# Two LayerNorms split by token tile, with weight and offset applied in the evacuation; a last projection placed ahead of the second LayerNorm; gate/up weights of the experts issued ahead of down weights

## The chip, the cores and the metric

The kernel runs on one core of one Trainium2 chip. The time is the device time of one execution in microseconds (us), and lower is better.

## What is computed

Two blocks follow each other on 256 tokens of width 1024, all in float32. The first (attention, convolutional feed-forward, sliding-window attention, feed-forward) is untouched by the change. The second is this, cut to what matters here:

```
h = _gdn_mixer(x, ...)                                        # gated delta rule, ends in a 2048 -> 1024 projection
x = _layernorm(ALPHA * x + h, ln_g[0], ln_b[0])               # LayerNorm 1
h = _hier_moe(x, w_group, b_group, w_router, b_router, w_gate, w_up, w_down)
x = _layernorm(ALPHA * x + h, ln_g[1], ln_b[1])               # LayerNorm 2
x = x + sigmoid(x @ pe_w_gate) * (p @ pe_w_proj)              # last gate (1024 -> 1024) and projection (256 -> 1024)

def _layernorm(t, g, b): (t - mean) * rsqrt(var + 1e-5) * g + b
def _hier_moe: one group of four, in it the best two of eight experts, each expert:
    (silu(x @ w_gate) * (x @ w_up) * weight) @ w_down         # 32 experts, 1024 -> 256 -> 1024
```

## The kernel before, in words

Five engines run programs written out by hand and meet at semaphores. SyncE issues the weight transfers; no scheduler orders anything. The 256 tokens stand as two tiles of 128 (`t` is 0 or 1). `xres` holds the running sum, `hT` its transpose (features on partitions), `acc` and `wb` are four PSUM banks each.

**LayerNorm** (`layernorm(c, ...)`, lines 1594 and 2031, and the loop at line 2317 on GpSimd). VectorE adds the mixer's or the experts' output to `xres` for tile 0 (line 2039), takes statistics (2043, 2044), does the same for tile 1, and only then ScalarE takes one root over both tiles (1597). VectorE subtracts the mean and multiplies by the weight vector for tile 1 (2054) and tile 0 (2056), ScalarE scales tile 1 (1599), GpSimd adds the offset to tile 1 (2321), VectorE scales and offsets tile 0 (2058). When both tiles are whole, TensorE transposes 16 blocks (`transpose_res`, 920), VectorE and ScalarE copy them into `hT` (1843, 1458), and the next product starts when all copies are done: the router's logits (1185) after LayerNorm 1, the last gate (1339) after LayerNorm 2. After the logits VectorE picks experts (`route`, from 2069; its first operation on them is line 2073), counts tokens per expert, and turns out the lists with which tokens are gathered (`gather`, 1215).

**Experts** (`routed`, line 1220 and its counterparts at 1631 and 2151). The 32 experts go in 16 pairs; a pair holds up to 64 tokens for each of its two experts. Pair j uses slot j % 2 of the two weight slots of `W` (gate and up weights, four transfers of 1024 KB) and of `wd_even`/`wd_odd` (down weights, two transfers of 1024 KB). TensorE's order is written out by hand. In each turn j of the loop it does: `up(j+1)` (line 1231), `turn(j)` (transposes of the activated rows, 1240), `spread(j)` (line 1246: a product that spreads each expert's combine weights and places over 64 partitions, from which VectorE makes the scatter matrix `sel_out` in 2163 and 2166), `scatter(j-1)` (1256, adds the pair's output to the tokens' rows in `acc`) and `down(j)` (1270). ScalarE copies the turned rows (1640) and half of the output (1649), VectorE the other half (2173). SyncE's loop (`routed_later`, line 667) is, for j from 0:

```python
sp.wait_ge(r_up, j + 1)          # up(j) has ended: its slot of W is free
rfront(j + 2, s)                 # gate and up weights, four transfers (L636)
sp.wait_ge(r_down, 2 * j + 2)    # down(j) has ended
rdown(j + 2, s)                  # down weights, two transfers (L642)
```

SyncE's program is strictly in order, so `rfront(j+3)` stands behind `rdown(j+2)` and its wait.

**Tail.** After the last scatter TensorE transposes the inputs `p` (1329), ScalarE copies them (`pT`, 1684), and after LayerNorm 2 TensorE does for each of the four half tiles 16 records for the gate (1339) and 4 for the projection (1343); ScalarE takes the sigmoid per tile (1688), VectorE multiplies (2225) and adds (2226), SyncE writes the tile out.

Of the kernel before, what the change touches and what calls it, by code (L numbers as in the profile page):

```python
# [30 lines left out]
ALU = mybir.AluOpType  # L31
# [3 lines left out]
P = 128  # L35
T = 256
TT = T // P
D = 1024
# [117 lines left out]
def build(nc, a, consts, comb_dram, out):  # L156
    ctx = ExitStack()
    with ctx:
# [81 lines left out]

        sel_in = work.take(TT, SLOTS)
        xg = work.take(2, KT, 2 * CAP)
        sgr = work.take(2, HID)
        aS = work.take(2, HID)
        aR = work.take(2, 2 * CAP)
        yR = work.take(D)
        sel_out = work.take(2, T)
# [57 lines left out]
        lrs = sb("lrs", [P, TT])  # L305
        lg = sb("lg", [P, TT, 36])
# [14 lines left out]
        combT = sb("combT", [EXPERTS, 2, T])  # L321
        pt_in = sb("pt_in", [P, TT, 2 * P])
        pT = sb("pT", [P, 2, T])
        acc = ctx.enter_context(nc.psum_tensor("acc", [P, 4, 512], F32))
# [14 lines left out]
        s_colT, s_cols = sem("cols_transposed"), sem("cols_ready")  # L339
        s_ang, s_sin = sem("angles_ready"), sem("sines_ready")  # L340
# [70 lines left out]
        for g in ffn:  # L411
# [36 lines left out]
        s_added, s_lnroot, s_lnvar = sem("ln_input_ready"), sem("ln_root"), sem("ln_var")  # L448
        s_small = sem("small_weights_in")

        rt_pe, rt_dve, rt_act = sem("router_tensor"), sem("router_vector"), sem("router_scalar")
        RT_LOGITS, RT_COUNTED, RT_TRANSPOSED = 1, 2, 3
# [3 lines left out]
        (r_sel, r_gath, r_xa, r_xd, r_wa, r_wd, r_up, r_silu, r_act, r_turned, r_aR, r_down, r_rows, r_selout,  # L456
# [3 lines left out]
                                         "act", "act_transposed", "aR_ready", "down", "rows_spread", "sel_out_ready",  # L460
# [5 lines left out]
        ple_pe, ple_act, s_wpe = (sem(f"ple_{n}") for n in ("tensor", "scalar", "weights_in"))  # L466
# [42 lines left out]
        def _(sp):  # L509
# [142 lines left out]
            def ple_proj():  # L652
                sp.dma_start(view(1, 0, (2, D)), a["pe_w_proj_2"][0].rearrange("(k p) n -> p k n", p=P))\
                    .then_inc(s_wpe, 16)
# [8 lines left out]
            sp.dma_start(comb_dram, combT[:]).then_inc(s_comb_out, 16)  # L663
# [17 lines left out]
            with sp.If(sp.value_load(most_i[0:1, 0:1]) < CAP + 1):  # L681
                in_pairs(sp, PAIRS - 2, routed_later)
                sp.wait_ge(r_up, PAIRS - 1)
                for half in range(2):
                    ple_gate(half)
                sp.wait_ge(r_up, PAIRS)
                ple_proj()
# [1694 lines left out]
```

## Time and profile before

| what | value |
|---|---|
| median of 3 runs | 1696.82 us (1695.87 to 1698.32) |
| the profiled execution's own time | 1694.57 us |
| its span, first to last instruction | 1692.8 us |
| TensorE matmul busy | 1528.6 us, 90% of the span |
| VectorE, ScalarE, GpSimd busy | 595.2, 381.7, 103.9 us |
| mean granted TensorE clock | 0.959 of full |
| read from HBM | 243.21 MB |

The profile is of one execution. Its rows count from the first instruction, and what lies between span and own time (1.8 us) is around the program. TensorE is busy nearly everywhere, but the share over the whole span says nothing on a stage: the part that the change touches begins at about 1311 us (LayerNorm 1), and there each stage has its own limit. A float32 matmul of 512 columns appears as two records, so `up` of 16 products is 32 records.

### The profile page before, as it was taken

The numbers are of one execution on the slowest core, as the hardware profiler recorded it, in microseconds if no ns is written. First come the engines' busy times: TensorE is split into PE (matmuls) and PEld (weight loads), VectorE is DVE, ScalarE is ACT, GpSimd is POOL, SyncE is SP. The second block draws the span as 40 slices with busy tenths as digits, with TensorE's granted clock in tenths as the row PEclk, the third lists the DMA queues.
The fourth block names the chain that finished last, engine by engine and source line by source line (L and its number), as shares of the span: only waits on it lengthen the run. The fifth ranks groups of instructions, "written<-read, shape, count | busy, mean of one in ns | idle before, by whom it ended". The sixth has DMA issues, their size and how long they took to land.

```text
span 1692.8 us, 24977 instructions
## 1 busy us (share of the span) xinstructions
PE 1528.6 (90%) x10000; PEld 1025.6 (61%) x10005; DVE 595.2 (35%) x1322; ACT 381.7 (23%) x801; POOL 103.9 (6%) x124
## 2 busy tenths in 40 slices
PE   6998999998996999997899999999789499989978
PEld 4554777775664877775678888788664443323323
DVE  2233322222333332232376566765640511111131
ACT  2222222222222222212222333223310111101110
POOL 1000000000000000000201221122100000000000
PEclk9999999999997999997899999999989699999989
DMA  8352444435404344435221122202202568998840
GB/s 235 100 148 87 147 157 158 156 127 136 109 29 149 125 149 149 149 99 174 75 76 27 51 76 76 76 7 95 101 2 100 225 248 346 377 362 355 351 171 25
DMA packets 149194, 245.63 MB, mean 145 GB/s; under 512 B 17066, under 2 KB 124194, under 8 KB 136818
## 3 DMA queue, kind: packets, MB, share of 16 engines
q1 hardware_dynamic: 147696, 241.78, 41.3%
q0 software_dynamic: 720, 2.28, 0.5%
q8 instruction: 69, 1.13, 0.3%
q10 hardware_dynamic: 690, 0.28, 0.1%
q14 instruction: 19, 0.16, 0.0%
HBM read 243.21 MB, written 1.11 MB: 144 GB/s over the span
## 4 chain that ended last, share of the span: by engine, by line
PE 79%; DMA 6%; DVE 6%; ACT 4%; issue 2%; SPq 1%; POOL 1%; ACTq 0%; POOLq 0%; DVEq 0%
PE wb L879 18%; PE acc L898 9%; PE wb L972 7%; DMA W<-in_experts_gate_up_dram 5%; PE wb L777 5%; PE wb L1231 4%; PE wb L977 4%; PE acc L855 3%; PE acc L1173 3%; PE acc L1073 2%; PE acc L1256 2%; PE wb L1270 2%; PE acc L1078 2%; PE acc L1065 2%; PE acc L1339 2%
## 5 line engine op out<-in xcount | busy, mean ns | idle before, releaser
L879 PE MATMUL wb<-hT,W 128*128 128x256 f32 x1408 | 308.0, 379 | 0.6 <-DVE hT L1737 0.6
L879 PEld LDWEIGHTS wb<-hT,W 128*128 128x128 f32 x1408 | 267.4, 190 | 45.1 <-issue 9.6
L898 PE MATMUL acc<-W,work 128*128 128x512 f32 x352 | 154.8, 592 | 2.1 <-DVE work L1825 2.1
L1231 PE MATMUL wb<-W,work 128*64 128x512 f32 x512 | 114.6, 600 | 18.6 <-DMA W<-in_experts_gate_up_dram 18.6
L972 PE MATMUL wb<-hT,W 128*128 128x256 f32 x512 | 122.5, 393 | 0.0
L898 PEld LDWEIGHTS acc<-W,work 128*128 128x128 f32 x352 | 66.7, 190 | 78.4 <-issue 77.3
L972 PEld LDWEIGHTS wb<-hT,W 128*128 128x128 f32 x512 | 97.5, 196 | 14.1
L1445 ACT ACTIVATE work<-work,cols 128x256 f32<-128x256 f32 x88 | 48.0, 592 | 218.3 <-DVE work L1805 218.2
L1231 PEld LDWEIGHTS wb<-W,work 128*64 128x64 f32 x512 | 39.9, 138 | 91.3 <-issue 91.2
L1805 DVE TENSOR_TENSOR work<-wb,work 128x512 f32<-128x512 f32 x44 | 30.4, 692 | 166.0 <-PE wb L879 155.8
L777 PE MATMUL wb<-W,hT 128*128 128x384 f32 x256 | 87.7, 492 | 1.1 <-DMA W<-in_w_qkv_a_dram 1.1
L1813 DVE SCALAR_TENSOR_TENSOR work<-work,cols 128x255 f32<-128x255 f32 x88 | 42.6, 484 | 80.5 <-ACT work L1445 73.7
L1885 DVE SCALAR_TENSOR_TENSOR mixer<-wb,cols,mixer 128x254 f32<-128x254 f32 (+1 forms) x128 | 61.5, 481 | 20.9 <-ACT mixer L1479 9.5
L777 PEld LDWEIGHTS wb<-W,hT 128*128 128x128 f32 x256 | 46.9, 190 | 33.0 <-issue 3.5
L977 PE MATMUL wb<-W,hT 128*128 128x256 f32 x256 | 62.9, 390 | 0.0
L855 PE MATMUL acc<-W,work 128*128 128x512 f32 x128 | 59.9, 617 | 2.4 <-ACT work L1430 2.4
L1256 PE MATMUL acc<-work 128*128 128x512 f32 x128 | 59.2, 605 | 0.0
L1173 PE MATMUL acc<-W,wide 128*128 128x512 f32 x128 | 55.4, 594 | 1.6 <-issue 0.9
L1065 PE MATMUL acc<-work 64*64 64x64 f32 x1280 | 51.0, 223 | 3.7 <-DVE work L1962 0.2
L2163 DVE TENSOR_SCALAR work<-wb,cst 128x256 f32<-128x256 f32 x16 | 7.7, 484 | 130.3 <-PE wb L1246 130.3
L1073 PE MATMUL acc<-work 64*64 64x64 f32 x1280 | 53.0, 222 | 0.0
L1073 PEld LDWEIGHTS acc<-work 64*64 64x64 f32 x1280 | 44.4, 136 | 11.6 <-DVE work L1950 7.0
(333 smaller groups left out, 1932.4 us busy)
## 6 DMA issues: line engine op xcount, KB each, us to landing
W<-in_experts_gate_up_dram SPq DMA_DIRECT2D x64, 1024.0 KB, 11.6
W<-in_w_up_dram SPq DMA_DIRECT2D x44, 1024.0 KB, 7.8
W<-in_w_down_dram SPq DMA_DIRECT2D x22, 1024.0 KB, 5.1
W<-in_gdn_w_in_dram SPq DMA_DIRECT2D x16, 1024.0 KB, 9.4
wide<-in_experts_down_dram SPq DMA_DIRECT2D x16, 1024.0 KB, 6.8
work<-in_experts_down_dram SPq DMA_DIRECT2D x16, 1024.0 KB, 7.1
W<-in_w_qkv_a_dram SPq DMA_DIRECT2D x24, 512.0 KB, 6.7
W<-in_gdn_w_in_dram SPq DMA_DIRECT2D x16, 512.0 KB, 5.2
```

Of the source, the lines that this page charges most:

```text
L777: ins = pe.matmul(wb[:, t, 0:384], hT[:, k, tok], w[:, k, :], start=k == 0, stop=k == KT - 1)
L855: ins = pe.matmul(all_acc[2 * t + n], oT[:, f, t * P:(t + 1) * P], w_o(l, s)[:, f, n * 512:(n + 1) * 512], start=False, stop=False, skip_g ...
L879: ins = pe.matmul(wb[:, bank, half * T:(half + 1) * T], w[:, kt, f * P:(f + 1) * P], hT[:, kt, :], start=kt == 0, stop=kt == KT - 1)
L898: ins = pe.matmul(all_acc[2 * t + n], aT[:, s, f, t * P:(t + 1) * P], w_down(s)[:, f, n * 512:(n + 1) * 512], start=False, stop=False, ski ...
L972: ins = pe.matmul(wb[:, tile // 2, tile % 2 * T:(tile % 2 + 1) * T], w[:, k, tile % 2 * P:(tile % 2 + 1) * P], hT[:, k, :], start=k == 0, ...
L977: ins = pe.matmul(wb[:, 2, t * T:(t + 1) * T], hT[:, k, t * P:(t + 1) * P], w_z(s)[:, k, :], start=k == 0, stop=k == KT - 1)
L1065: ins = pe.matmul(half_col(h, d, t, v), AM[h, d, t, v, h], XI[h, d, t, v, :], start=True, stop=True)
L1073: ins = pe.matmul(half_col(h, 2 + d, t, v), YI[h, d, t, v, :], GI[h, d, t, v, :], start=True, stop=True)
L1173: ins = pe.matmul(all_acc[2 * t + n], OT[:, f, t * P:(t + 1) * P], w_out(f // 8)[:, f % 8, n * 512:(n + 1) * 512], start=f == 0, stop=f == ...
L1231: ins = pe.matmul(wb[x * CAP:(x + 1) * CAP, s, :].rearrange("p (h c) -> p h c", h=2), xg[:, s, k, x * CAP:(x + 1) * CAP], w_both(s, x)[:, ...
L1256: ins = pe.matmul(all_acc[2 * t + h], sel_out[:, j % 2, t * P:(t + 1) * P], yR[:, h * 512:(h + 1) * 512], start=False, stop=False, skip_gr ...
L1885: ins = dve.scalar_tensor_tensor(c[:, dst], u[:, src], cols[:, row, bass.ds(tap_col(j, tile, i), 1)], c[:, dst], ALU.mult, ALU.add)
```

## The change

1. **LayerNorm by tile.** Tile 0 gets its own root and ScalarE normalises it alone (`Identity` with scale 1/std and bias `nmr` = -mean/std); tile 1 is normalised by one VectorE operation. TensorE transposes tile 0, then tile 1 (`transpose_hat`), before weight and offset. These are applied on the way out of PSUM, where features stand on partitions (`evac_hat`, with a small new table `lnc`), and the product after it waits for each pair of blocks apart (`hT_tile`). `xres` itself gets weight and offset afterwards: tile 0 in two GpSimd operations, tile 1 in two VectorE operations (`affine`), which stand between `evac_hat` and `route`.
2. **Scatter matrix.** `spread`, its table of places and the two VectorE operations on PSUM go. VectorE instead makes `weighed(j+2)` from SBUF (`weigh`, two operations), TensorE transposes it in `turn` (four transposes, not two), and ScalarE copies the whole bank (512 columns, not 256).
3. **Weights.** SyncE issues the gate and up weights of pair i+3 as soon as `up(i+1)` has ended, ahead of the down weights of pair i+2.
4. **Tail.** The projection's weights get their own place and are loaded first; its products run right after the experts, ahead of the transposes of LayerNorm 2, and ScalarE copies them to SBUF (`pj`). The last scatter goes by token tile and LayerNorm 2 may start on tile 0 when its half is done. The sigmoid, product and sum go by half tile.

The core of the diff:

```diff
+            def transpose_hat(c):
+                if c:
+                    pe.wait_ge(ple_act, 5)
+                for t in range(TT):
+                    if t:
+                        pe.wait_ge(s_hat, c + 1)
+                    else:
+                        pe.wait_ge(s_lnroot, 3 * c + 2)
...
-                act.activation(lrs[:], mv[:, :, 1], ACT.Sqrt, bias=const("lneps")).then_inc(s_lnroot, 1)
-                act.wait_ge(s_lnvar, 2 * c + 2)
-                act.activation(xres[:, 1, :], xres[:, 1, :], ACT.Copy, scale=lrs[:, 1:2]).then_inc(s_lnroot, 1)
+                act.wait_ge(s_lnvar, 3 * c + 1)
+                act.activation(lrs[:, 0:1], mv[:, 0, 1:2], ACT.Sqrt, bias=const("lneps")).then_inc(s_lnroot, 1)
+                act.wait_ge(s_lnvar, 3 * c + 2)
+                act.activation(xres[:, 0, :], xres[:, 0, :], ACT.Identity, bias=nmr[:], scale=lrs[:, 0:1])\
+                    .then_inc(s_lnroot, 1)
...
+            def evac_hat(c):
+                for b in (0, 2):
+                    dve.wait_ge(s_trn, 20 + 4 * c + b + 1)
+                    for k in (2 * b, 2 * b + 1):
+                        ins = dve.tensor_scalar(hT[:, k, :], wb[:, b, k % 2 * T:(k % 2 + 1) * T],
+                                                lnc[:, c, 0, k:k + 1], lnc[:, c, 1, k:k + 1], ALU.mult, ALU.add)
+                    ins.then_inc(s_hT, 1)
+            def affine(c):
...
+                link(dve.tensor_tensor(xres[:, 1, :], xres[:, 1, :], gain[:], ALU.mult))
+                dve.tensor_tensor(xres[:, 1, :], xres[:, 1, :], offset[:], ALU.add).then_inc(s_xres, 1)
...
-                pool.wait_ge(s_lnroot, 2 * c + 2)
-                pool.tensor_tensor(xres[:, 1, :], xres[:, 1, :], offset[:], ALU.add).then_inc(s_xres, 1)
+                pool.wait_ge(s_trn, 20 + 4 * c + 4)
+                pool.tensor_tensor(xres[:, 0, :], xres[:, 0, :], gain[:], ALU.mult).then_inc(pool_chain, 1)
+                pool.wait_ge(pool_chain, c + 1)
+                pool.tensor_tensor(xres[:, 0, :], xres[:, 0, :], offset[:], ALU.add).then_inc(s_xres, 1)
...
-            def routed_later(j, s, _more):
-                sp.wait_ge(r_up, j + 1)
-                rfront(j + 2, s)
-                sp.wait_ge(r_down, 2 * j + 2)
-                rdown(j + 2, s)
+            def routed_later(i, s, _more):
+                sp.wait_ge(r_up, i + 2)
+                rfront(i + 3, 1 - s)
+                sp.wait_ge(r_down, 2 * i + 2)
+                rdown(i + 2, s)
...
+            projected(0, 0)
+            layernorm(1)
+            for t, n in ((0, 1), (1, 0), (1, 1)):
+                projected(t, n)
+            evac_hat(1)
```

**SyncE, end of the experts' loop** (`W` are gate and up weights, `wide` and `work` the down weights of an even and an odd pair). Before:

```order
L636 DMA W<-in_experts_gate_up_dram 128x2048 [waits routed_up]
L636 DMA W<-in_experts_gate_up_dram 128x2048 x3
L642 DMA wide<-in_experts_down_dram 128x2048 [waits routed_down]
L642 DMA wide<-in_experts_down_dram 128x2048
L636 DMA W<-in_experts_gate_up_dram 128x2048 [waits routed_up]
L636 DMA W<-in_experts_gate_up_dram 128x2048 x3
L642 DMA work<-in_experts_down_dram 128x2048 [waits routed_down]
L642 DMA work<-in_experts_down_dram 128x2048
```

Changed:

```order
L645 DMA W<-in_experts_gate_up_dram 128x2048 [waits routed_up]
L645 DMA W<-in_experts_gate_up_dram 128x2048 x3
L651 DMA wide<-in_experts_down_dram 128x2048 [waits routed_down]
L651 DMA wide<-in_experts_down_dram 128x2048
L651 DMA work<-in_experts_down_dram 128x2048 [waits routed_down]
L651 DMA work<-in_experts_down_dram 128x2048
L662 DMA work<-in_pe_w_proj_dram 128x2x1024 [waits routed_up]
L657 DMA W<-in_pe_w_gate_dram 128x4x1024 x2
```

The last gate and up weights moved ahead of the down weights of the pair before them, and so at every pair: the first line here is pair 15 and stands ahead of pair 14's down weights (`wide`), behind which it stood.

**TensorE, one pair in the experts' loop.** Before:

```order
L1231 MATMUL wb<-W,work 64x512 x16
L1240 MATMUL wb<-cst,work 128x128 x2
L1246 MATMUL wb<-combT,cst 64x512 x2
L1256 MATMUL acc<-work 128x512 x4
L1270 MATMUL wb<-wide,work 64x512 x8
```

Changed:

```order
L1263 MATMUL wb<-W,work 64x512 x16
L1273 MATMUL wb<-cst,work 128x128 x2
L1275 MATMUL wb<-cst,work 128x128 x2
L1286 MATMUL acc<-work 128x512 x4
L1300 MATMUL wb<-wide,work 64x512 x8
```

The two products of line 1246 are gone, and two more transposes (line 1275) stand in their place.

**TensorE, the tail.** Before:

```order
L1329 MATMUL wb<-cst,pt_in 128x128 x4
L920 MATMUL wb<-cst,xres 128x128 x16
L1339 MATMUL acc<-W,hT 128x512 x8
L1343 MATMUL wb<-W,pT 128x512 x2
L1339 MATMUL acc<-W,hT 128x512 x8
```

Changed:

```order
L1352 UNCONDITIONAL_BRANCH
L1359 MATMUL wb<-cst,pt_in 128x128 x4
L1367 MATMUL wb<-work,pT 128x512 x8
L947 MATMUL wb<-cst,xres 128x128 x16
L1378 MATMUL acc<-W,hT 128x512 x32
```

The projection (1343, four times two products) moved as one block of eight ahead of the transposes of `xres`.

## Rows read from the trace of the kernel before

**Rows 1.** Busy time by stretch: length, engines (instructions), TensorE clock, DMA share, GB/s.

```profile
1400.00:1434.00 34.00, 31.03 (x126) 10.63 (x124) 4.71 (x10) 3.79 (x8) 0.00 (x0) 1.00 0.93 372
...
1634.00:1651.00 17.00, 4.77 (x22) 3.69 (x20) 10.95 (x14) 2.66 (x5) 3.39 (x1) 0.60 0.00 1
```

**Rows 2.** Longest waits of the experts (1360 to 1635): in total, times, longest.

```profile
PE wb L1231 <- DMA W<-in_experts_gate_up_dram: 18.6, 9, 4.8
```

**Rows 3.** Timeline of SyncE, pairs 14 and 15: start, us, instruction.

```profile
1588.23 0.80 SPq L642 DMA_DIRECT2D wide<-in_experts_down_dram  x2
1589.08 2.22 SPq L636 DMA_DIRECT2D W<-in_experts_gate_up_dram  x4
```

**Rows 4.** Timeline of TensorE in two pairs: start, us, line, [idle before].

```profile
1572.52 7.09 PE L1231 MATMUL wb<-W,work 128*64 128x512 f32 x32 [0.64 <-DMA W<-in_experts_gate_up_dram]
...
1590.65 7.09 PE L1231 MATMUL wb<-W,work 128*64 128x512 f32 x32 [2.47 <-DMA W<-in_experts_gate_up_dram]
1597.67 0.44 PE L1240 MATMUL wb<-cst,work 128*128 128x128 f32 x2
1598.04 1.07 PE L1246 MATMUL wb<-combT,cst 32*64 32x512 f32 x4
1599.05 3.70 PE L1256 MATMUL acc<-work 128*128 128x512 f32 x8
...
1606.16 7.04 PE L1231 MATMUL wb<-W,work 128*64 128x512 f32 x32
```

**Rows 5.** Busy time by stretch, transfers without a pause (columns as in rows 1).

```profile
1402.00:1414.00 12.00, 12.00 (x48) 3.89 (x44) 1.66 (x4) 1.89 (x4) 0.00 (x0) 1.00 1.01 425
```

**Rows 6.** First up of the experts (chain), and that of pair 3 (timeline).

```profile
1356.10 7.02 PE wb L1231 x32
...
1398.62 7.04 PE L1231 MATMUL wb<-W,work 128*64 128x512 f32 x32
```

**Rows 7.** LayerNorm 1: the chain that ended last, then the timeline.

```profile
1310.89 1.23 DVE xres L2039
1312.14 0.70 DVE bst L2043
...
1323.48 3.38 PE wb L920 x16
...
1316.80 0.29 ACT L1597 ACTIVATE lrs<-mv,cst 128x2 f32<-128x2 f32 x1 [9.90 <-DVE mv L2044]
...
1320.06 3.36 POOL L2321 TENSOR_TENSOR xres<-xres,offset 128x1024 f32<-128x1024 f32 x1 [98.71 <-ACT xres L1599]
...
1332.75 0.23 DVE L2073 TENSOR_TENSOR lg<-acc,br 128x72 f32<-128x72 f32 x1 [5.04 <-PE acc L1185]
```

**Rows 8.** Timeline of GpSimd, then VectorE, in the mixer.

```profile
1151.02 2.05 POOL L2277 TENSOR_TENSOR work<-work,gB 128x512 f32<-128x512 f32 x2 [31.90 <-ACT work L1536]
...
1147.64 0.69 DVE L1986 TENSOR_TENSOR work<-work,gK 128x512 f32<-128x512 f32 x1
...
1152.40 1.21 DVE L1993 TENSOR_TENSOR work<-work 128x512 f32<-128x512 f32 x1
```

**Rows 9.** Tail: the chain that ended last; then one group of instructions.

```profile
1634.54 1.23 DVE xres L2039
...
1651.56 7.10 PE acc L1339 x16
1658.67 1.72 PE wb L1343 x4
...
1686.17 1.03 ACT wide L1688
...
L1649 ACT ACTIVATE work<-wb 128x512 f32<-128x512 f32 x16 | 9.6, 597 | 81.6 <-PE wb L1270 81.6
```

**Rows 10.** A late up after a wait (timeline), and a stretch without waits.

```profile
1521.33 8.58 PE L1231 MATMUL wb<-W,work 128*64 128x512 f32 x32 [4.77 <-DMA W<-in_experts_gate_up_dram]
...
1360.00:1380.00 20.00, 20.00 (x110) 8.72 (x108) 3.47 (x7) 2.87 (x6) 0.00 (x0) 1.00 0.55 211
```

More of the change, by code:

```diff
@@ L239, in build @@
         work.again()
+        proj_at = work.at
         sel_in = work.take(TT, SLOTS)
+        work.take(D)
+        w_proj = work.mem[:, proj_at:proj_at + 2 * D].rearrange("p (k n) -> p k n", k=2)
         xg = work.take(2, KT, 2 * CAP)
@@ L244, in build @@
         aS = work.take(2, HID)
-        aR = work.take(2, 2 * CAP)
+        turned = work.take(2, 4 * P)
+        aR = [turned[:, s, 0:2 * P].rearrange("p (f c) -> p f c", f=2) for s in range(2)]
+        sel_out = [turned[:, s, 2 * P:4 * P] for s in range(2)]
         yR = work.take(D)
-        sel_out = work.take(2, T)
+        weighed = work.take(2, TT, 2, CAP)
         wd_odd = work.take(2, 2, D)
@@ L464, in build @@
         r_back = [sem(f"routed_back_loaded{s}") for s in range(2)]
-        ple_pe, ple_act, s_wpe = (sem(f"ple_{n}") for n in ("tensor", "scalar", "weights_in"))
+        ple_pe, ple_act, s_wpe, s_wproj = (sem(f"ple_{n}") for n in ("tensor", "scalar", "weights_in", "proj_in"))
         def view(s, unit, shape):
@@ L1325, in _ @@
                 feed(2, 6)
+                pe.wait_ge(r_scat, PAIRS)
+                pe.sem_inc(s_acc, 1)
             for k in range(2):
@@ L1332, in _ @@
             pe.wait_ge(ple_act, 1)
-            transpose_res(2, 7)
-            hT_plain(2)
-            pe.wait_ge(s_wpe, 48)
+            pe.wait_ge(s_wproj, 16)
+            for t in range(TT):
+                for n in range(2):
+                    for k in range(2):
+                        ins = pe.matmul(wb[:, 2 * t + n, :], pT[:, k, t * P:(t + 1) * P],
+                                        w_proj[:, k, n * 512:(n + 1) * 512], start=k == 0, stop=k == 1)
+                    ins.then_inc(ple_pe, 1)
+            transpose_hat(1)
             for t in range(TT):
@@ L2171, in routed @@
                             window(j + 2)
+                            weigh(j + 2)
                         dve.wait_ge(r_down, 2 * j + 2)
@@ L2216, in _ @@
             layernorm(0, s_mixed, 2, 12)
-            evac_plain(1)
+            evac_hat(0)
+            affine(0)
             route()
@@ L2220, in _ @@
             layernorm(1, r_scat, PAIRS, 14)
-            evac_plain(2)
+            evac_hat(1)
+            affine(1)
             for t in range(TT):
-                dve.wait_ge(ple_act, t + 2)
-                x2 = xn[:, t, :].rearrange("p (n c) -> p n c", n=2)
-                link(dve.tensor_tensor(x2, x2, wb[:, 2 * t:2 * t + 2, :], ALU.mult))
-                dve.tensor_tensor(xn[:, t, :], xn[:, t, :], xres[:, t, :], ALU.add).then_inc(s_xres, 1)
+                for n in range(2):
+                    dve.wait_ge(ple_act, 6 + 2 * t + n)
+                    if t == n == 0:
+                        dve.wait_ge(s_xres, 14)
+                    half = slice(n * 512, (n + 1) * 512)
+                    link(dve.tensor_tensor(xn[:, t, half], xn[:, t, half], pj[:, t, half], ALU.mult))
+                    dve.tensor_tensor(xn[:, t, half], xn[:, t, half], xres[:, t, half], ALU.add).then_inc(s_xres, 1)
         @block.gpsimd
@@ L2357, in laid_out @@
     rows["experts_gate_up"] = both.transpose(1, 3, 0, 2, 4).reshape(EXPERTS, P, 2, KT * HID)
+    both = _np.stack([_np.asarray(rows[f"ln_{n}_2"])[0] for n in "gb"], 1)
+    rows["ln_columns"] = both.reshape(2, 2, KT, P).transpose(3, 0, 1, 2)
     rows["experts_down"] = down.reshape(EXPERTS, 2, P, D).transpose(0, 2, 1, 3).reshape(EXPERTS, P, 2 * D)
```

217 lines of the change are left out of this document (121 added, 96 removed).

## The prediction

> **What bounds the kernel now.** I read the busy time by stretch first, because the change touches only the last fifth of the program. It has three parts: LayerNorm 1 with the router, the experts, and LayerNorm 2 with the tail. In the experts TensorE is busy 31.03 of 34 us while the transfers run at 0.93 of their capacity and 372 GB/s; around LayerNorm 2 it is busy 4.77 of 17 us, so there the end is set by the small operations of the other engines [rows 1]. The list of waits says what TensorE lacks in the experts: the gate and up weights, 9 times and 18.6 us in all [rows 2]. SyncE's timeline says why they are late. Pair 15's weights could go once `up(13)` has ended, at 1572.52 + 7.09 = 1579.6 [rows 4], but they are issued at 1589.08, right behind pair 14's down weights, which wait for `down(12)` [rows 3]. The queue runs dry meanwhile, though when it has work it moves 425 GB/s [rows 5].
>
> **The change, part by part.** The sum is made against the profiled execution (1694.57 us), which lies 2.25 us under the median of 1696.82.
>
> *Experts.* Before, from the first `up` at 1356.10 [rows 6] to the last scatter's end at 1634.5 [rows 9] it is 278.4 us. `up(3)` starts at 1398.62 [rows 6] and `up(15)` at 1606.16 [rows 4]: 207.5 us for 12 pairs, 17.3 each. I split the stage there.
> A pair whose weights are there takes 1606.16 - 1590.65 = 15.5 us [rows 4]. `spread` has 1599.05 - 1598.04 = 1.0 of it, the two transposes of `turn` 1598.04 - 1597.67 = 0.37. The change removes the first and adds two more transposes: 15.5 - 1.0 + 0.4 = 14.9 us.
> Can the transfers follow? A pair needs six transfers of 1024 KB, 6.29 MB, at 425 GB/s 14.8 us. So the two are nearly equal, and it depends on the lead. In the new order a pair's gate and up weights are issued 8 us before the down weights and 23 us before they are needed (two of `turn`, `scatter`, `down` at 7.9 and one `up` at 7.0); they take 4.19 MB / 425 = 9.9 us and some 1.6 from issue to first byte (an estimate), so they land 11.5 us early. If the rate were 403 (15.6 a pair), 12 pairs would use up 8.4 of that. Down weights stand behind them by up to 10 us, but are needed 26 us after issue. So I expect no wait: 12 x 14.9 = 178.8, **saves 28.7** (18.6 of waits, 7.7 of shorter pairs, the rest slow matmuls after a wait, below).
> Ahead of `up(3)` nothing waits for weights now. In pair 0 the copy of the turned rows, until now hidden by `spread`, lies open, since there is no scatter: 512 columns take 0.60 [rows 9], and nothing is won; in pair 1 0.6 is won. **Saves 0.5.** Behind `up(15)` stand two more `spread` and a wait for VectorE's copy of 0.4: 2 x 0.64 + 0.4, **saves 1.8.**
> Costs beside the path: the wider copy on ScalarE (0.60) lies beside `scatter` (3.7 [rows 4]). VectorE's two operations of `weigh` have four-dimensional operands and no row; the nearest, of 512 columns, is 0.69 [rows 8], so 1.4 at most, against a budget of 8 us of `turn` to `down`. If that cover were gone, `turn` would wait for it. I take zero.
>
> *LayerNorm 1.* Before, 21.9 us from the first addition (1310.89) to VectorE's first operation on the logits (1332.75) [rows 7]. After: tile 0's statistics end at 1313.8, root 0.3, then reciprocal and bias on VectorE behind tile 1's addition (1315.5), normalisation on ScalarE 1.2 to 1316.7; 8 transposes at half of 3.38 to 1318.5. Tile 1: statistics end at 1317.2 (its two of 0.70 start 0.4 later than before), root, then one VectorE operation of 1024 columns. It has no row; the addition of the same width takes 1.23 and is the upper bound, half of it the lower; I take 0.8. Transposes from 1318.6, the first evacuation done at 1320.2, the 32 records of the router (5.0, as between 1327.6 and 1332.7 now) end at 1325.3. That alone would save 7.4.
> But VectorE is not there yet. `affine` stands ahead of `route`: two operations with both operands in SBUF, at the same time as GpSimd's two. In the mixer such a VectorE operation took 1.21 where it takes 0.69, while GpSimd ran two until 1153.07: it ended 0.5 after them [rows 8]. And GpSimd's 1024 columns took 3.36 [rows 7] where two of 512 take 2.05 [rows 8], the first 1.2 of it beside VectorE's line 2058. So they take turns. GpSimd 1320.4 to 1322.5, VectorE to 1323.8, GpSimd to 1325.9, VectorE to 1327.1, two fills 0.7: first operation on the logits at 1327.8, 4.9 saved. With one small operation less in `route`, **saves 5.1**; 7.6 without the turns. The Trainium skill (SBUF — State Buffer, "Who interferes with whom") says that a VectorE instruction with two SBUF inputs and a GpSimd one that reads SBUF block each other for the whole instruction, whoever was first; by that rule it is the 5.1.
>
> *Tail.* From the last scatter's end, before: gate products start after 17.0 us (1651.56), take 34.6 with the projection's four blocks of 1.72, and from the first sigmoid of tile 1 (1686.17) 6.6 remain [rows 9]. After: input transposes to 1.3, their copy to 2.0, projection 6.9 to 8.9. ScalarE copies its first block (to 4.5), only then loads the root's table (1.3) and takes root 0 at 6.3, later than VectorE has statistics (1.2); tile 1's statistics stand behind the reciprocal and end at 8.5, tile 1 is normalised at 9.9. ScalarE's three copies end at 10.6, and TensorE transposes only then (`ple_act` 5): to 13.4, first evacuation and start of the gate at 13.6, **3.4 saved**. Gate alone: 34.6 - 6.9 = 27.7, **6.9 saved**. End by half tiles: sigmoid 0.6 for 1.0, two VectorE operations 0.7 for 1.2 each, **1.5 saved**. The affine operations lie beside the gate's first 6.9. The gate's weights (8.4 MB) are issued at `up(14)`'s end, some 26 us ahead, behind 3.1 MB: landed 2 us after the last scatter, needed 11 later.
>
> **Sum:** 28.7 + 0.5 + 1.8 + 5.1 + 3.4 + 6.9 + 1.5 = 47.9. Profile 1646.7, median **1648.9 us**. Bounds: a pair 14.8 to 15.3 (29.9 to 23.9), LayerNorm 1 4 to 8.5, tail 10 to 13: 40 to 54, so 1643 to 1657. That is this case's own range.
>
> **The rivals.**
> *Transfers become the bound* (0.10). The 425 GB/s are of 12 us; if 372 [rows 1] is all that holds over a stage, a pair takes 16.9, 12 pairs 202.9, and 24.1 of the gain goes: 1673. For it: demand and PE time differ by 0.1 us a pair. Against: the 372 contain the pauses. The Trainium skill (DMA: Bandwidth & Descriptors, "Where 436 GB/s comes from") says that the HBM side binds at about 358 GB/s for each core; by that a pair would take 17.6 and the time would be 1681. The 17.3 us a pair of now, pauses included, are 364 GB/s, so the trace disagrees.
> *The LayerNorms give nothing back* (0.05): ScalarE's queue, with the table's load and the copies, keeps the transposes as late as now, so the 5.1 and 3.4 go, and half of the projection's 6.9 comes out on the path: 1661. For it: root 0 waits 5 us behind a copy. Against: 3.4 us of GpSimd leave the chain in both.
> *Slower: the clock falls* (0.03). With no pause TensorE works 250 us on end. The one `up` that ran partly slow took 8.58 for 7.09 [rows 10], in a stretch where the granted clock was at its lower level of 1.2 GHz for 3.4 us: 0.44 lost per us. If sustained work halves the clock, the gain is gone from 109 us on; at 1.2 GHz through all 248 us it costs 109 and the time is 1758. For it: such load is new here. Against: in 20 us without any pause the clock stood at 1.00 [rows 10], and that slow `up` came behind 4.77 us of idleness.
> *The new order changes nothing* (0.01): the queue had other work anyway.
>
> **How the numbers follow.** Forecast 0.81, rivals 0.10, 0.05, 0.03, 0.01. A measurement tells 0.2% (3.4 us) from no change. All but the last two are faster by more: 0.96, same 0.01, slower 0.03. For the range, the forecast's 1643 to 1657 is widened upwards to the second rival's 1661.
>
> **What would show it.** No wait of TensorE for gate and up weights from pair 3 on, and `up` to `up` 14.9; transfers at 420 GB/s or more in stretches of 34 us. GpSimd's and VectorE's affine operations longer than alone, one after the other, and 17 us from first addition to logits. Gate products 13.6 us after the last scatter. Waits for weights with the transfer share at 1.00 would mean the first rival; granted clock at its lower level with TensorE busy, the third.

## The result, and the profile after

The changed kernel takes **1640.32 us** (median of 4 runs, 1638.83 to 1642.48). On the same chip the kernel before took 1697.57 (1695.87 to 1701.22). The ratio is 0.9662, 95% interval 0.9644 to 0.9679: faster. The forecast was 1648.9 with a range of 1643 to 1661, so the time lies 2.7 us below the range. The change gave back 57.3 us where 47.9 were expected.

The profiled execution took 1642.48 us, its span is 1640.7. In it the first addition of LayerNorm 1 starts at 1314.35, 3.46 us later than before [rows 7], though nothing ahead of it was changed. In the profiles of the experiments, where that part is untouched too, the addition starts anywhere between 1309.35 and 1314.31, and TensorE's first product between 9.91 and 11.51 without the one following the other; what moves them is open. So the two traces are compared from that addition to the end of the span: 381.9 us before, 326.35 after, 55.55 less. By parts:

| part | before | after | saved | forecast |
|---|---|---|---|---|
| LayerNorm 1 and route, first addition to the gather's first product | 34.73 | 29.53 | 5.2 | 5.1 |
| from there to `up(0)` | 10.41 | 9.62 | 0.8 | 0 |
| `up(0)` to `up(3)` | 42.59 | 41.95 | 0.6 | 0.5 |
| `up(3)` to `up(15)`, 12 pairs | 207.54 | 173.68 | **33.9** | **28.7** |
| `up(15)` to the last scatter's end | 28.34 | 25.89 | 2.4 | 1.8 |
| tail, to the span's end | 58.3 | 45.68 | 12.6 | 11.8 |

The busy time by stretch comes first. Columns as in rows 1; the last stretch is the tail.

```profile
1400.00:1434.00 34.00, 34.00 (x141) 12.40 (x138) 5.22 (x12) 5.38 (x11) 0.00 (x0) 1.00 0.99 400
1532.00:1566.00 34.00, 34.00 (x138) 12.40 (x136) 6.20 (x14) 5.38 (x11) 0.00 (x0) 1.00 1.01 420
1595.00:1612.00 17.00, 14.01 (x47) 7.11 (x47) 10.47 (x17) 9.07 (x15) 4.45 (x2) 1.00 0.00 1
```

TensorE is busy all 34 us where it was 31.03, and 14.01 of 17 in the tail where it was 4.77 [rows 1]. The list of waits has no wait of TensorE for a transfer any more in the experts [rows 2]. One pair in TensorE's timeline (the next `up`, in the last row, is cut off by the end of the window):

```profile
1453.34 7.04 PE L1263 MATMUL wb<-W,work 128*64 128x512 f32 x32
1460.31 0.44 PE L1273 MATMUL wb<-cst,work 128*128 128x128 f32 x2
1460.58 0.38 PE L1275 MATMUL wb<-cst,work 128*128 128x128 f32 x2
1460.80 3.60 PE L1286 MATMUL acc<-work 128*128 128x512 f32 x8
1464.33 3.65 PE L1300 MATMUL wb<-wide,work 128*64 128x512 f32 x16
1467.82 2.74 PE L1263 MATMUL wb<-W,work 128*64 128x512 f32 x12
```

`up` to `up` is 14.47 to 14.48 us in every pair from 3 on, where 14.9 was forecast. The four transposes take 1460.80 - 1460.31 = 0.49; the forecast had 0.74. The transfers are the other half of the reading. In the list of DMA issues (tile, count, KB, median us from issue to landing) the two rows are of 1400 to 1414 and of 1545 to 1560:

```profile
W<-in_experts_gate_up_dram SPq DMA_DIRECT2D x4, 1024.0 KB, 8.6
...
W<-in_experts_gate_up_dram SPq DMA_DIRECT2D x4, 1024.0 KB, 15.5
```

The queue falls behind TensorE all the way, by 6.9 us in ten pairs, and no wait shows it yet. The last of a pair's four transfers landed some 8 us before its `up` at pair 5 (issued at about 1404.6, 11.6 us to landing, `up(5)` at 1424.40), and about 1 us before it at pair 15 (about 1548.8, 19.2 us, `up(15)` at 1569.13). At 420 GB/s the 6.29 MB of a pair take 14.98 us, and a pair of TensorE takes 14.47.

LayerNorm 1, its timeline:

```profile
1314.35 1.22 DVE L2108 SCALAR_TENSOR_TENSOR xres<-xres,acc 128x1024 f32<-128x1024 f32 x1 [48.67 <-PE acc L1208]
...
1321.00 0.81 DVE L2122 TENSOR_SCALAR xres<-xres,mv,lrs 128x1024 f32<-128x1024 f32 x1
...
1323.65 4.56 PE L1221 MATMUL acc<-wr,hT 128*128 128x36 f32 x32
1323.68 2.35 POOL L2397 TENSOR_TENSOR xres<-xres,gain 128x1024 f32<-128x1024 f32 x1 [98.88 <-PE wb L947]
1324.42 2.70 DVE L1906 TENSOR_TENSOR xres<-xres,gain 128x1024 f32<-128x1024 f32 x1
...
1326.11 3.20 POOL L2399 TENSOR_TENSOR xres<-xres,offset 128x1024 f32<-128x1024 f32 x1
1327.15 3.25 DVE L1907 TENSOR_TENSOR xres<-xres,offset 128x1024 f32<-128x1024 f32 x1
...
1331.12 0.23 DVE L2137 TENSOR_TENSOR lg<-acc,br 128x72 f32<-128x72 f32 x1
```

From the first addition to the first operation on the logits it is 16.77 us (21.86 before [rows 7], forecast 17.0). The router's products end at 1328.2; VectorE comes 2.9 us later, since its two operations take 2.70 and 3.25, each ending about 1.1 us after GpSimd's: the turns of the forecast.

The tail, from the last scatter (the first row, of eight products, ends at 1595.02):

```profile
1591.31 3.71 PE L1286 MATMUL acc<-work 128*128 128x512 f32 x8
...
1597.23 7.13 PE L1367 MATMUL wb<-work,pT 128*128 128x512 f32 x16 [0.69 <-ACT pT L1728]
1599.26 0.60 ACT L1732 ACTIVATE W<-wb 128x512 f32<-128x512 f32 x1 [2.07 <-PE wb L1367]
1599.87 1.28 ACT L1638 ACT_TABLE_LOAD   x1
...
1605.36 1.97 PE L947 MATMUL wb<-cst,xres 128*128 128x128 f32 x16 [0.99 <-ACT W L1732]
...
1607.76 27.73 PE L1378 MATMUL acc<-W,hT 128*128 128x512 f32 x64 [0.44 <-DVE hT L1898]
...
1635.53 0.60 ACT L1742 ACTIVATE wide<-acc 128x512 f32<-128x512 f32 x1 [6.27 <-PE acc L1378]
```

The gate starts 12.74 us after the scatter (17.0 before [rows 9], forecast 13.6) and takes 27.73 alone. The transposes wait for ScalarE's copies, as their releaser says.

### The profile page after: what moved, and what is told of

The parts are those of the page before. It is cut to its first block, busy times and chain, and to the rows that moved or that the text cites. A ratio compares the mean times of both kernels' runs of the same rounds, so it can differ in the third digit from the quotient of the medians.

```text
span 1640.7 us, 24955 instructions
## 1 busy us (share of the span) xinstructions
PE 1509.3 (92%) x9966; PEld 1021.2 (62%) x9971; DVE 601.6 (37%) x1333; ACT 388.0 (24%) x813; POOL 108.7 (7%) x127
## 4 chain that ended last, share of the span: by engine, by line
PE 86%; DVE 6%; ACT 4%; issue 2%; DMA 1%; POOL 1%; ACTq 0%; SPq 0%; DVEq 0%; POOLq 0%
PE wb L891 19%; PE acc L910 9%; PE wb L1007 7%; PE wb L1263 7%; PE wb L789 5%; PE wb L1012 4%; PE acc L867 4%; PE wb L1300 3%; PE acc L1286 3%; PE acc L1208 3%; PE acc L1108 2%; PE acc L1113 2%; PE acc L1100 2%; PE acc L1378 2%; PE wb L792 1%
## 5 line engine op out<-in xcount | busy, mean ns | idle before, releaser
L789 PEld LDWEIGHTS wb<-W,hT 128*128 128x128 f32 x256 | 47.9, 194 | 33.9 <-issue 5.4
L1527 ACT ACTIVATE mixer<-mixer 128x256 f32<-128x256 f32 x32 | 13.3, 417 | 163.2 <-DVE mixer L1954 163.2
## 6 DMA issues: line engine op xcount, KB each, us to landing
W<-in_experts_gate_up_dram SPq DMA_DIRECT2D x64, 1024.0 KB, 11.6
```

The lines of the kernel that those rows point to most:

```text
L789: ins = pe.matmul(wb[:, t, 0:384], hT[:, k, tok], w[:, k, :], start=k == 0, stop=k == KT - 1)
```

## The experiments

The theory: the experts gain by weights that are issued earlier and by a shorter pair, and its size rests on three prices (`spread`, two more transposes, the transfers' rate). The first rival: the transfers are as much the bound as TensorE. "Pair" is `up` to `up`. All medians are beside runs of the kernel before on the same chip (1696.8 to 1697.7).

**The new order of the weights alone, in the kernel before.**

```diff
-                sp.wait_ge(r_up, j + 1)
-                rfront(j + 2, s)
-                sp.wait_ge(r_down, 2 * j + 2)
-                rdown(j + 2, s)
+                sp.wait_ge(r_up, i + 2)
+                rfront(i + 3, 1 - s)
+                sp.wait_ge(r_down, 2 * i + 2)
+                rdown(i + 2, s)
...
```

> The kernel before with the new order of the experts' weights alone. Theory 1 (late gate and up weights are what the order cures, and the rest of the pair stays): no wait of TensorE for weights from pair 3 on, a pair takes the 15.5 us of the pairs without a wait, 12 pairs 186 for 207.5; the time falls by 21 to 23 us, to about 1675. Theory 2 (the transfers are the bound at some 372 GB/s): 16.9 us a pair and 5 us gained, 1692.

Measured: 1677.41 us (1676.23 to 1678.26), ratio 0.9883 (0.9866 to 0.9899). No wait for weights is left, the 12 pairs take 185.45 us, 15.45 each. The time from issue to landing of gate and up weights late in the stage (1560 to 1600) and early (1400 to 1420):

```profile
W<-in_experts_gate_up_dram SPq DMA_DIRECT2D x4, 1024.0 KB, 10.4
...
W<-in_experts_gate_up_dram SPq DMA_DIRECT2D x4, 1024.0 KB, 10.0
```

At 15.45 us a pair the queue keeps up. The order alone is worth 20.3 us by the medians; theory 1 holds, and theory 2 (16.9 us a pair) is out.

**The changed kernel with the old order of the weights.** The same lines the other way.

> The changed kernel with the old order of the experts' weights. Theory 1: the wait comes back in every second pair, and only the pair's shorter TensorE work (14.5 for 15.5) is kept on it: two pairs take some 33.5 us, 12 pairs 201 for 173.7, the time is about 1668. Theory 2 (a shorter pair is enough, the order gives little): under 1650.

Measured: 1681.03 us (1677.99 to 1686.1), ratio 0.9896 (0.988 to 0.9913). The expectation missed by 13 us: the 12 pairs take 215.8 us, 17.98 each, more than the longer pairs of the kernel before (17.3). This profile is of the slowest of the four executions (1686.1, 5 us above the median), so the typical excess is smaller. A late `up` of this kernel and the next one:

```profile
1450.08 10.06 PE L1259 MATMUL wb<-W,work 128*64 128x512 f32 x32 [4.59 <-DMA W<-in_experts_gate_up_dram]
...
1467.58 7.04 PE L1259 MATMUL wb<-W,work 128*64 128x512 f32 x32
```

and the busy time of that stretch:

```profile
1434.00:1468.00 34.00, 29.41 (x110) 10.26 (x106) 4.11 (x10) 3.99 (x8) 0.00 (x0) 0.90 0.87 355
```

The wait is of 4.59 us, and the `up` behind it takes 10.06 instead of 7.04, at a mean granted clock of 0.90 for the stretch (part of it at the lower level, 1.2 GHz). In the 12 pairs there are six such waits of 4.06 to 4.61, 26.8 us in all (18.6 before [rows 2]), and the six `up` behind them take 8.76 to 10.06. A shorter pair with the old order makes the pauses longer, and each costs up to 3 us once more. So the two edits are not additive: the order gave 20.3 us in the kernel before, and taking it away costs 40.7 in the changed kernel; the shorter pair is worth something only with the new order.

**The changed kernel with a dead `spread` back in each pair,** of 32 rows, and in a second kernel of 128 rows:

```diff
+                    if j:
+                        pe.wait_ge(r_yd, j)
+                    spread(j)
...
```

> The changed kernel with a dead product of spread's own shape (32 rows, two halves of 64 columns) put back between turn and scatter, into the bank that was spread's; nothing reads it. The pair was forecast at 14.9 and measured 14.5. Theory A (spread cost more than its own 1.0: products behind it started later): a pair takes 15.5 to 15.6, 1.0 to 1.1 more, so 16 pairs give 17 us and 1657. Theory B (four transposes are cheap because they stand in a row, and spread is only its own 0.86 of columns): 15.3 to 15.35, 14 us more, 1654.

> As e3, but the dead product has 128 rows instead of 32. If it is the small tile (32 rows) that delays its neighbours, a pair is some 0.1 us shorter than in e3 (1.6 us over the kernel); if only the number of columns counts, both take the same.

Measured: 1658.8 us (1657.86 to 1660.06), ratio 0.9774 (0.9758 to 0.979), and 1657.44 (1655.93 to 1659.62), 0.976 (0.9744 to 0.9777). Pairs of 15.67 and 15.68. TensorE with 32 rows:

```profile
1463.67 0.38 PE L1275 MATMUL wb<-cst,work 128*128 128x128 f32 x2
1463.98 1.07 PE L1282 MATMUL wb<-cst 32*64 32x512 f32 x4
1464.98 3.70 PE L1293 MATMUL acc<-work 128*128 128x512 f32 x8
1468.61 3.65 PE L1307 MATMUL wb<-wide,work 128*64 128x512 f32 x16
```

`spread` costs 1.20 us a pair, not the 1.0 between its start and the scatter's: it starts 0.31 after the last transposes' start where the scatter starts 0.22 after it, and `scatter` to `down` grows from 3.53 to 3.63. So theory A holds, with a pair a little above its 15.5 to 15.6, and B is out. How many rows its operands have does not count: the pairs are equal, and the 1.4 us between the two medians lie within the spread of their executions. This is one mis-sized price of the forecast.

**The changed kernel without the two transposes of the weights.**

```diff
-                    for t in range(TT):
-                        ins = pe.transpose(wb[:, s, (2 + t) * P:(3 + t) * P],
-                                           weighed[:, s, t].rearrange("p x c -> p (x c)"), ident)
...
-                        act.activation(turned[:, j % 2, :], wb[:, j % 2, :], ACT.Copy).then_inc(r_aR, 1)
+                        act.activation(turned[:, j % 2, 0:2 * P], wb[:, j % 2, 0:2 * P], ACT.Copy).then_inc(r_aR, 1)
...
+                link(dve.memset(turned[:, :, 2 * P:4 * P], 0.0))
```

> The changed kernel without the two transposes of the router's weights in each pair: the turned copy is 256 columns wide again, and the matrix that scatters the outputs is left at zero (left out: the experts' contribution to the output). Theory: transposes in a row cost the 0.11 us that they lie apart in the trace of the changed kernel (four in 0.49 us), so a pair falls from 14.47 to 14.25 us, 16 pairs give back 3.5 us: 1636.8 us. Rival: they cost the 0.185 us each of my prediction (two more transposes as 0.37): a pair of 14.10, 6 us less: 1634.4 us. Second rival: at 14.25 us a pair the transfers end the pair (about 14.8 us at 425 GB/s), the lead of 11.5 us is eaten at 0.55 us a pair and nothing shows within 12 pairs; if a pair shows waits of TensorE for weights nonetheless, the lead was smaller than I estimated.

Measured: 1637.47 us (1636.85 to 1639.52), ratio 0.9651 (0.9632 to 0.9671). A pair is 14.25 us, as the theory has it, so a transpose in a row of them costs 0.11 and the rival's 0.185 is out. It closes the account of the pair: 15.45 - 1.20 = 14.25, and two transposes 0.22 make 14.47. The last `up` shows more (the window ends within its row):

```profile
1550.28 7.04 PE L1263 MATMUL wb<-W,work 128*64 128x512 f32 x32
...
1564.73 5.80 PE L1263 MATMUL wb<-W,work 128*64 128x512 f32 x26
```

Only this pair is 14.45 us long. Its weights were issued from 1543.10 on, in 1.76 us, and the last of the four transfers took 20.0 us: it landed between 1564.4 and 1564.9, where `up(15)` begins. So the lead had just run out, as the wait of 0.2 us suggests; a run further down shows what follows.

**The changed kernel with four of eight scatter products left out.**

```diff
+                    if j < PAIRS - 1:
+                        pairs = [(0, 0), (1, 0)]
```

> The changed kernel with four of the eight scatter products of pairs 0 to 14 left out (left out: the experts' contribution to token tile 1, all but the last pair's). A pair of TensorE falls from 14.47 to about 12.7 us. Theory: the transfers are the next bound: they ran at 420 GB/s over every stretch of 34 us in the changed kernel, 6.29 MB a pair is 14.98 us, and a transfer's time to landing grew from 8.6 to 15.5 us from the first to the last pairs (e1, at 15.45 us a pair, stayed at 10). So the lead is used up after some five pairs, TensorE waits for weights in every later pair, and pair 3's to pair 15's up still lie about 171 us apart (12 x 14.98 less some 9 us of lead), where TensorE alone would need 152: 15 halved scatters give back 26 us on TensorE but only some 8 to 10 of the time, 1631 us. Rival: the waits of about 2.3 us a pair let the clock fall as in e2, products after a wait run slower, and a pair ends above 15: 1640 us or more. Second rival: the transfers can go faster than 420 GB/s when they are asked to, the pair is 12.7 throughout: 1614 us.

Measured: 1634.68 us (1633.92 to 1635.62), ratio 0.9634 (0.9615 to 0.9653). From pair 3 on the pairs take 12.76, 12.76, 12.75, 13.78 and then 14.92 to 14.99 each; `up(3)` to `up(15)` is 171.69. Three `up` in a row:

```profile
1487.45 8.78 PE L1263 MATMUL wb<-W,work 128*64 128x512 f32 x32 [1.95 <-DMA W<-in_experts_gate_up_dram]
1502.42 7.09 PE L1263 MATMUL wb<-W,work 128*64 128x512 f32 x32 [0.29 <-DMA W<-in_experts_gate_up_dram]
1517.38 7.09 PE L1263 MATMUL wb<-W,work 128*64 128x512 f32 x32 [1.99 <-DMA W<-in_experts_gate_up_dram]
```

and the busy time of one stretch:

```profile
1464.00:1498.00 34.00, 31.73 (x132) 11.79 (x128) 4.83 (x11) 5.12 (x11) 0.00 (x0) 0.95 1.01 420
```

TensorE waits, the transfers' share is 1.01 and they move 420 GB/s: the bound is the transfers, 14.96 us a pair. The lead lasts three pairs and not five: a pair's weights are issued two pairs less one `up` before they are needed, which is 18.5 us here (2 x 12.76 - 7.04) and 21.9 in the changed kernel. Of 26 us taken from TensorE the time falls by 5.6, where 8 to 10 were expected. By the profile 2.0 of it lie between `up(3)` and `up(15)`. The second rival (faster transfers on demand) is out. The first is only half out: an `up` of 8.78 follows a wait, but since the transfers set the pace, its 1.7 us come out of the next wait (0.29 for 1.95).

**GpSimd's weight and offset held back until VectorE's are done.**

```diff
+                pool.wait_ge(s_xres, 11 + 2 * c)
```

> The changed kernel with GpSimd's multiplication and addition of the weight and offset of a token tile held back until VectorE's of the same step are done, so that the two engines no longer share SBUF's port there. Theory: the 2.70 and 3.25 us of VectorE's two operations are turns taken with GpSimd's; alone they are 1.2 to 1.3 each, so the second ends near 1327 in place of 1330.4 and the first operation on the logits starts up to 2.5 us earlier, if the router's products (1328.2) let it: 1637.8 us. Rival: GpSimd's two operations then fall on the route's own small operations and the gather, lengthen those by as much, and the time stays at 1640 or grows by up to 2 us.

Measured: 1640.67 us (1639.67 to 1641.05), ratio 0.9669 (0.965 to 0.9689), the time of the changed kernel. The timeline:

```profile
1323.30 1.22 DVE L1906 TENSOR_TENSOR xres<-xres,gain 128x1024 f32<-128x1024 f32 x1
1324.55 1.22 DVE L1907 TENSOR_TENSOR xres<-xres,offset 128x1024 f32<-128x1024 f32 x1
...
1328.35 0.17 DVE L2129 TENSOR_TENSOR rB<-rB,cst 128x8 f32<-128x8 f32 x1
1328.37 2.35 POOL L2400 TENSOR_TENSOR xres<-xres,offset 128x1024 f32<-128x1024 f32 x1
1328.55 0.16 DVE L2130 TENSOR_REDUCE rA<-rB 128x2 f32<-128x8 f32 x1
1328.74 2.00 DVE L2131 TENSOR_TENSOR goh<-rB,rA 128x8 f32<-128x8 f32 x1
```

Alone VectorE's operations take 1.22, and the logits start 2.8 us earlier. But then an operation of 8 columns with two inputs in SBUF takes 2.00 us instead of 0.17: it ends at 1330.74, with GpSimd's (1330.72). The reduction with one input is not held up. To `up(0)` 0.25 us are left of 2.8. The turns are shown, and the rival (they only move) is what holds for the time. By the Trainium skill (SBUF — State Buffer, "Who interferes with whom") the ports that the two engines share are an exclusive lock, and a VectorE instruction contends for them with a GpSimd one that reads SBUF if it has two SBUF inputs, not if it has one; the 2.00 us here and the 0.16 of the reduction agree.

**Tail: input transposes and their copy inside the last pair, the root's table and root 0 ahead of the projection's copies, and the transposes of tile 0 waiting for one bank each.**

```diff
-            projected(0, 0)
-            layernorm(1)
+            layernorm(1, lambda: projected(0, 0))
...
+                    if j == PAIRS - 1:
+                        pe.wait_ge(r_aR, j)
+                        turn_p()
```

> The changed kernel with the four transposes of p and their copy done inside the last pair, the root's table load and the first root ahead of the copies of the projection, and the turns of the last normalised tile waiting for one bank each. Theory: behind the last scatter the projection can start at once (0.9 us after it where it was 2.2), and the roots no longer stand behind the copies: the gate products start 9.9 us after the last scatter where they started 12.7, 2.8 us less, 1637.5 us. Rival: the projection's products were never the end of that chain (the second tile's normalisation is), so only the table load counts, 1.3 us: 1639 us.

Measured: 1636.83 us (1636.35 to 1638.08), ratio 0.965 (0.963 to 0.9669). The chain in the timeline:

```profile
1588.32 3.71 PE L1294 MATMUL acc<-work 128*128 128x512 f32 x8
...
1592.86 7.10 PE L1373 MATMUL wb<-work,pT 128*128 128x512 f32 x16 [0.83 <-issue]
1599.80 2.16 PE L947 MATMUL wb<-cst,xres 128*128 128x128 f32 x16
...
1602.39 27.73 PE L1384 MATMUL acc<-W,hT 128*128 128x512 f32 x64 [0.43 <-DVE hT L1910]
```

The gate starts 10.36 us after the last scatter (12.74), at 0.4 more in the last pair. By the profile that is 2.0 us, and the theory holds to 0.5 at the gate's start. The transposes now follow the projection without a pause, so the projection is on the chain, and the rival is out. The median is 3.5 lower than that of the changed kernel, but the two were not measured side by side.

**Projection behind the second LayerNorm.** With it ScalarE's four copies of the projection move behind that LayerNorm, so the transposes no longer wait for them.

```diff
-            pe.wait_ge(ple_act, 1)
+            transpose_hat(1)
+            hT_plain(2)
             pe.wait_ge(s_wproj, 16)
...
```

> The changed kernel with the last projection put back behind the second LayerNorm: transposes of the residual first, then, once the normalised tiles are copied out of their PSUM banks, the eight products of the projection (7.1 us), then the gate. Theory: the projection is worth its 7.1 us less what the second tile's normalisation would in any case leave TensorE idle: the root and the first tile no longer stand behind a copy (0.6 + 0.3 us earlier), the transposes end about 10 us after the last scatter, their copies 12, the projection 19: gate start 18 to 19.2 us after the last scatter where it is 12.7, 5.3 to 6.5 us more, 1646 us. Rival (my prediction's term): the full 6.9 us, 1647.3 us. Rival 2: the LayerNorm is the chain and the projection was hidden already: no change, 1640.

Measured: 1648.66 us (1643.44 to 1649.6), ratio 0.971 (0.9692 to 0.9728), 8.2 more than the changed kernel beside it. Its profiled run, the 1643.44, has the gate 17.1 us after the last scatter: 4.4 more, somewhat below the expected 5.3. The other four runs took 1645.6 to 1649.6. Their mean granted clock was 0.963 to 0.964 where the profiled one had 0.965, but where they lost the time no profile shows. So the sign is certain and rival 2 is out, but between 4.4 and the full 6.9 this run does not decide.

**Weight and offset of LayerNorm 1 applied in the gather's copies, the residual's behind, in the experts' stage.**

```diff
-                    act.activation(xc[:, 0:4, c * P:(c + 1) * P],
-                                   wb[:, 2 if c else 0, :].rearrange("p (k c) -> p k c", k=4), ACT.Copy)\
+                    for k in range(4):
+                        ins = act.activation(xc[:, k, c * P:(c + 1) * P],
+                                             wb[:, 2 if c else 0, k * P:(k + 1) * P], ACT.Identity,
+                                             bias=lnc[:, 0, 1, k:k + 1], scale=lnc[:, 0, 0, k:k + 1])
...
-            affine(0)
```

> The changed kernel with weight and offset of the first LayerNorm applied to the gathered tokens as they are copied out of PSUM (4 copies of 128 columns per engine where one of 512 was), and the operations on the residual tiles put behind, into the experts' stage. Theory: the route no longer stands behind VectorE's two multiplications and additions (1324.4 to 1330.4), the first operation on the logits follows the router's products, 1328.3 where it was 1331.1: 2.8 us less; the narrow copies cost the first two pairs about 0.7 in all: 1638.2 us. Rival: the four narrow copies of each engine lie in front of the first pair's up products and the deferred operations hold up the experts' stage (a silu copy or turn waits for them): nothing is left, 1640 to 1643 us.

Measured: 1638.54 us (1636.95 to 1640.98), ratio 0.9656 (0.9636 to 0.9675). The gather starts 2.9 us earlier after the first addition. From there to `up(0)` 1.4 are lost, all of it in the gather's products (10.23 us at a granted clock of 0.50 at first, 8.83 at 0.70 in the changed kernel), and 0.8 more to `up(3)`, where the narrow copies and the deferred operations lie. Some 0.7 us is left, which the medians do not tell from nothing.

**Both together, and the changed kernel again beside it.**

> The edits of e7 (order of the tail) and e8 (weight and offset of the first LayerNorm in the gather's copies, the residual's behind) together. Measured apart: e7 10.4 us from the last scatter to the gate where it was 12.7, at 0.3 us more in the last pair (2.0 us less); e8 1.5 us less up to the first pair, 0.8 more in the pairs 0 to 2 (0.7 to 1.8 us less). Theory: they lie one behind the other and add up, 2.7 to 3.8 us less than the changed kernel on the same chip: about 1636.5 us against its 1640. Rival: the deferred operations on the residual tile still hold something up and the tail does not start earlier, so only e7's 2.0 are left: 1638 us.

> The changed kernel itself beside e9, for a comparison on one chip: 1640.3 us within 1.5 by the four runs so far; its first products will start between 9.9 and 11.1 us after the span's start, as in the profiles so far, and that start moves the whole span with it.

Measured: 1637.77 us (1636.33 to 1640.09), ratio 0.9652 (0.9635 to 0.967), and the changed kernel 1640.42 (1640.28 to 1641.65), ratio 0.9663 (0.9648 to 0.9679). It is 2.65 us less, where 2.7 to 3.8 were expected, and no less than with the tail's edit alone. The time is the rival's 1638, but not for the rival's reason: the gate does start 10.39 us after the last scatter. It is the other edit that gives nothing in this profile: `up(0)` follows the first addition 0.45 us earlier than in the changed kernel, and the pairs 0 to 2 take 0.8 more. The router's 32 products in the profile of both together, and with the late weights alone:

```profile
1319.94 7.04 PE L1223 MATMUL acc<-wr,hT 128*128 128x36 f32 x32
```

```profile
1323.09 4.56 PE L1223 MATMUL acc<-wr,hT 128*128 128x36 f32 x32
```

In the first profile LayerNorm 1 came 3.1 us earlier in the span, and the granted clock stood at its lower level (0.50) through the products; in the second it was at the upper for most of them. The first operation on the logits follows 16.45 us after the first addition, and 13.96 in the second (16.77 in the changed kernel): nearly all of what VectorE no longer takes is lost to slow products. The same holds over all profiles of the changed kernel and its variants: in the six in which the first addition starts between 1309.35 and 1311.44 the router's products take 7.04 us, in the other six (1313.19 to 1314.35) 4.55 to 4.57. In the changed kernel VectorE comes later anyway and hides most of it (16.77 and 17.10 us to the logits). So where LayerNorm 1 falls varies from run to run, and this part of the gain comes and goes. It does not follow the span's start, as had been expected: the first product came at 11.51 in the first profile and at 10.26 in the second, and LayerNorm 1 the other way round.

## Why the prediction was wrong, by its steps

*Right: what bounded the kernel, and the order.* The weights were late because of their order on SyncE: the order alone takes all waits away, and undone it brings them back.

*The step that failed: the size of a pair,* "15.5 - 1.0 + 0.4 = 14.9 us". It is 14.47, so 12 pairs saved 33.9 and not 28.7: 5.2 of the 7.7 us by which the profiles' sum passed the forecast (55.6 to 47.9). The runs show three pieces: the pair before was 15.45, `spread` was worth 1.20 and not 1.0, and two more transposes cost 0.22 and not 0.4. I took each price from one distance between starts of records, and both distances had an edge in them. The 0.37 of two transposes held the change to a product of another shape (0.27 with the scatter behind them), and `spread`'s 1.0 left out 0.2 around it. At these prices the part behind `up(15)` comes to 2 x (1.20 - 0.22) + 0.4 = 2.4, as measured. (The forecast's own 2 x 0.64 + 0.4 makes 1.7, not the 1.8 in its sum.)

*Right in what happened, by less margin than it said: the transfers.* The forecast had weights 11.5 us early throughout and saw no wait; there is none, but they were 8 us early at pair 5 and 1 us at pair 15. With a few pairs more, or a pair as short as 14.25 us, the wait would have been there, so this step came out partly by luck. It took 425 GB/s from 12 us and so 14.8 us a pair; the lasting rate is 420, 14.98 a pair. The lower end of the pair's bounds, 14.8, was put at the transfers' price, and that was a mistake of its own: within a stage of finite length a lead can be spent, and TensorE then runs below the transfers' time. That end is why the range missed. The first rival (372 GB/s as the bound, 1673 us) is out: the 372 held the pauses. By the Trainium skill (DMA: Bandwidth & Descriptors, "Where 436 GB/s comes from") the HBM side binds at some 358 GB/s for each core; here, with one core running, 419 to 420 lasted over four stretches of 34 us from 1434 on, and the measurement decides.

*LayerNorm 1: right,* 5.2 for 5.1. The turns of VectorE and GpSimd are shown by the run that orders them; the split by tile itself was undone in no run, and its gain is read from the two traces.

*From the router to `up(0)`: 0.8 not in the forecast.* The gather's products took 8.83 us where they took 9.61. In two kernels in which the granted clock was 0.70 over their first 5 us they took 8.83 and 8.81 (the changed kernel, and both edits together), and in two where it was 0.50, 10.23 and 10.08 (late weights, and tail order, whose code there is that of the changed kernel). So this goes with the clock, and varies from run to run; it is not shown to be a gain of the change.

*Tail: 12.6 for 11.8.* The chain went as told: root 0 at 6.25 us after the scatter (6.3), the transposes held by the copies to 10.34 (10.6). But from there to the gate it took 2.4 and not 3.0, since the transposes now run at the full clock behind the projection (all 16 in 1.97, at a granted clock of 1.00; 3.62 at 0.54 before). The stretch of the gate is 6.9 shorter, as forecast, and the end 1.4 (1.5). How the gain divides among the edits is another matter. The forecast gave the projection's move 6.9; the run without it is between 4.4 in its profile and 8.2 in the medians. By that profile the gate starts at 17.1 us even with the projection ahead of it, where before it was 17.0 without, so the rest of the edits would be worth 6.8 and not 3.4: the projection also keeps ScalarE's copies in front of the transposes.

*The remaining 1.7 us* between the profiles' 55.6 and the medians' 57.3 lie within the spread of the runs of the kernel before, 5.4 us. The rivals of the LayerNorms and of the falling clock did not come: the granted clock was 1.00 in every stretch read from 1400 to 1566. That new order "changes nothing" is refuted by the first run.

## What to carry to other kernels

Price an instruction that leaves or joins a full engine by the period of the whole loop with and without it, or give the sum the edges on both sides: a distance between two starts was off by 0.2 us for each of two edits, and a loop of 12 made 5 us of it. Where a stream of transfers and an engine need nearly the same time for a round, look at the time from issue to landing along the stage: its growth says that the stream is already behind, before a wait does, and how little the next edit on the engine can bring (26 us of products taken out gave 5.6). When one engine is freed of work that shares a port with another's, follow what the other's operation falls on next.

## What the runs showed that I had not expected

- Taking work from TensorE with late weights left made the pairs longer: 17.98 us against 17.3, because pauses of 4 us and more are each followed by an `up` of up to 10.06 us for 7.04.
- An operation of 8 columns can cost 2.00 us on VectorE while GpSimd runs one of 1024; with one input from SBUF it does not.
- Products of 32 rows and of 128 rows cost the same (15.67 and 15.68 us a pair).
- The kernel with the tail's edit is 3.5 us below the changed kernel by medians that were not measured side by side, and with both edits 2.65 beside it on one chip. In the pairs little is left: the transfers need 14.96 us each.
